# Prompt attention in two cache steps instead of four, and the prompt's output projection inside the last two cache steps

## What was changed

The prompt's heads are taken four in step 5 and four in step 6, with two buffers for the scores and the exponentials, so that neighbouring heads overlap. The output projection of the 256 prompt tokens is put into steps 7 and 8, four blocks in each, with its additions, squares, router products and part of its transposes. Its weights are loaded ahead of the last sample's V rather than behind it, and change slots with it. Behind the last step only the eight samples' projection is left: it uses their attention as the stationary operand in four column groups, sums the groups through a second product, and routes them by token. The first layer's route is only rewritten, not changed. In the ring, the second pair's gate weights now come ahead of the first pair's down weights; the former no longer wait for the projection, the latter wait for the samples' part.

```diff
-PROMPT_HEADS = [(), (), (), (), (), (0, 1), (2, 3), (4, 5), (6, 7)]
+PROMPT_HEADS = [(), (), (), (), (), (0, 1, 2, 3), (4, 5, 6, 7), (), ()]
+WO_STEPS = (7, 8)
...
-        s3 = region(0, 3 * P)
-        p3 = region(384, 3 * P)
+        s3, p3 = ([region(off, 3 * P) for off in two] for two in ((0, 1152), (384, 1536)))
...
-        mx3, rs3, ri3 = region(14842, 2), region(14844, 2), region(14846, 2)
+        mx3, rs3, ri3 = ([region(off + i, 2) for off in (14842, 15112)] for i in (0, 2, 4))
...
+        W_O = (4, 5)
         K_SLOT = [(4, 5), (6, 7), (1, 5), (4, 2), (3, 5), (6, 2), (4, 0), (6, 7)]
-        V_SLOT = [(0, 4), (6, 0), (6, 0), (4, 0), (7, 3), (1, 5), (3, 2), (4, 5)]
+        V_SLOT = [(0, 4), (6, 0), (6, 0), (4, 0), (7, 3), (1, 5), (3, 2), (1, 0)]
...
                 else:
                     sp.wait_ge(pv_out, NS)
-                load(0, DOWN0[layer], down, FT)
-                if layer == 1:
-                    sp.wait_ge(wo_out, KT)
-                load(1, GATE_ODD[layer], gate, KT)
+                    load(1, GATE_ODD[layer], gate, KT)
+                    sp.wait_ge(part_out, 4)
+                    load(0, DOWN0[layer], down, FT)
...
                     (pv_out, 5, load_v, 6, 0), (s_made, 24, load_v, 6, 1),
-                    (s_made, 26, load_v, 7, 0), (pv_out, 6, load_v, 7, 1),
-                    (pv_out, 6, load_w_o, 0, 0), (s_made, 28, load_w_o, 0, 1)):
+                    (s_made, 26, load_w_o, 0, 0), (pv_out, 6, load_w_o, 0, 1),
+                    (pv_out, 6, load_v, 7, 0), (s_made, 28, load_v, 7, 1)):
                 sp.wait_ge(ready, n)
...
+            def square_prompt(j):
+
+                act.wait_ge(wo_added, j + 1)
+                nc.scalar.activation(sqM[:, j, 0:NP_TOK], xT[:, j, 0:NP_TOK], ACT.Square).then_inc(sq_made, 1)
+                nc.scalar.activation(hT[:, j, 0:NP_TOK], xT[:, j, 0:NP_TOK], ACT.Copy, scale=gains[:, G_M + 1, j:j + 1])\
+                    .then_inc(hx_made, 1)
...
                 c = (s - 1) % 2
                 if prompt:
                     exp_prompt(prompt[0])
+                    exp_prompt(prompt[1])
+                if s == 7:
+                    act.wait_ge(k_stored, 80)
+                    act.wait_ge(stored, 64)
+                    square_prompt(0)
+                    square_prompt(1)
+                elif s == 8:
+                    square_prompt(3)
+                    square_prompt(4)
+                    square_prompt(5)
                 if s == 3:
                     keep_turned(7)
                     keep_parts(2, (PB[1], PB[2]))
...
-                for h in prompt[1:]:
-                    exp_prompt(h)
+                    exp_prompt(prompt[2])
+                    keep_po(prompt[0])
+                    scale_prompt(prompt[1])
+                    exp_prompt(prompt[3])
+                if s == 7:
+                    square_prompt(2)
+                elif s == 8:
+                    square_prompt(6)
+                    square_prompt(7)
                 act.wait_ge(pv_out, s)
...
+                    keep_pT(prompt[1])
+                    keep_po(prompt[1])
+                for h in prompt[2:]:
                     scale_prompt(h)
                     keep_pT(h)
                     keep_po(h)
-            act.wait_ge(k_stored, 80)
-            act.wait_ge(stored, 64)
-            square_and_root(2, sqM, wo_added, 0)
+            load_table(ACT.Sqrt)
+            act.wait_ge(part_out, 4)
+            nc.scalar.activation(parts[2][:, 0, :], PB[4][:, :], ACT.Copy).then_inc(part_kept, 1)
+            act.wait_ge(wo_added, KT + 1)
+            nc.scalar.activation(sqM[:, :, NP_TOK:T], xT[:, :, NP_TOK:T], ACT.Square).then_inc(sq_made, 1)
+            root_by_token(1)
 
...
+            def turn_tile(t):
+
+                t0, n = TILES[t]
+                for k in range(KT):
+                    last = tr(row_bank(1, t, k // 4)[0:n, (k % 4) * P:(k % 4 + 1) * P], hT[:, k, t0:t0 + n], ident)
+                return last
+
+            def turn_logits(t):
+
+                t0, n = TILES[t]
+                return tr(PB[2][0:n, t * by_token:t * by_token + 32 + NGRP + NE], lgT[0:32 + NGRP + NE, t0:t0 + n],
...
+            def attention_out(j):
+
+                if j == 0:
+                    pe.wait_ge(po_kept, H)
+                if j >= 2:
+                    pe.wait_ge(wo_added, j - 1)
+                for h in range(H):
+                    if j == 0 and h % 4 == 0:
+                        arrived(pe, "w_o", W_O[h // 4])
+                    last = mm(PB[j % 2][:, 0:NP_TOK], slot(W_O[h // 4], 4)[:, h % 4, j * P:(j + 1) * P], aT[:, h, 0:NP_TOK],
+                              start=(h == 0), stop=(h == H - 1))
+                last.then_inc(wo_out, 1)
+                if j:
+                    sum_and_route(1, sqM, j - 1)
...
                     project(2 * s + 2, first_half)
                 if prompt:
                     prompt_logits(prompt[0])
+                if s in WO_STEPS:
+                    attention_out(4 * (s - WO_STEPS[0]))
                 pe.wait_ge(pm_made, s)
                 wait_for(pe, att_made, s - 1)
                 tr(PB[5][0:H, 128:256], pmx, ident).then_inc(pm_turned, 1)
+                if prompt:
+                    prompt_logits(prompt[1])
+                if s in WO_STEPS:
+                    attention_out(4 * (s - WO_STEPS[0]) + 1)
                 if s == 3:
                     turn(7)
...
                 if prompt:
+                    prompt_logits(prompt[2])
                     prompt_turn(prompt[0])
-                for h in prompt[1:]:
-                    prompt_logits(h)
+                    prompt_values(prompt[0])
+                    prompt_logits(prompt[3])
+                if s in WO_STEPS:
+                    attention_out(4 * (s - WO_STEPS[0]) + 2)
                 pe.wait_ge(rs_made, s)
                 mm(PB[5][:, 264:272], ones, rsum, start=True, stop=True).then_inc(den_out, 1)
+                if s == NS:
+                    attention_out(KT - 1)
                 if s >= 2:
                     pe.wait_ge(ov_made, s - 1)
...
-                    prompt_values(prompt[0])
+                    prompt_turn(prompt[1])
+                    prompt_values(prompt[1])
+                    prompt_turn(prompt[2])
+                    prompt_values(prompt[2])
+                if s == WO_STEPS[0]:
+                    attention_out(3)
+                if s == NS:
+                    sum_and_route(1, sqM, KT - 1)
+                    pe.wait_ge(hx_made, HX + 2 * KT)
+                    turn_tile(0)
                 pe.wait_ge(ov_made, s)
                 pe.wait_ge(vec_own, s)
...
                         last.then_inc(vt_out, 1)
-                for h in prompt[1:]:
-                    prompt_turn(h)
...
-                    prompt_values(h)
                 if s < NS:
                     open_step(s + 1)
+                if prompt:
+                    prompt_turn(prompt[3])
+                    prompt_values(prompt[3])
+            pe.wait_ge(wo_added, KT)
+            turn_tile(1)
+            pe.wait_ge(lgT_made, 2)
+            turn_logits(0)
+            turn_logits(1)
             pe.wait_ge(att_made, NS + 1)
-            pe.wait_ge(po_kept, H)
+            for half in range(2):
+                for h in range(H):
+                    c = h % 4
+                    last = mm(PB[4 + half][32 * c:32 * c + 32, :], aT[:, h, T - 32:T],
+                              slot(W_O[h // 4], 4)[:, c, 512 * half:512 * (half + 1)],
+                              start=(h < 4), stop=(h >= 4), tile_position=(0, 32 * c))
+            last.then_inc(part_out, 1)
+            pe.wait_ge(part_kept, 8)
             for j in range(KT):
-                if j >= 2:
-                    pe.wait_ge(wo_added, j - 1)
-                for h in range(H):
-                    if j == 0 and h % 4 == 0:
-                        arrived(pe, "w_o", W_O[h // 4])
-                    last = mm(PB[j % 2][:, 0:T], slot(W_O[h // 4], 4)[:, h % 4, j * P:(j + 1) * P], aT[:, h, :],
-                              start=(h == 0), stop=(h == H - 1))
-                last.then_inc(wo_out, 1)
-                if j >= 2:
-                    sum_and_route(1, sqM, j - 2)
-                    turn_h(1, j - 2)
-            sum_and_route(1, sqM, KT - 2)
-            sum_and_route(1, sqM, KT - 1)
-            turn_h(1, KT - 2)
-            turn_h(1, KT - 1)
+                last = mm(PB[1][:, 256 + NS * j:256 + NS * (j + 1)], parts[2][:, j // 4, (j % 4) * P:(j % 4 + 1) * P],
+                          const("sum4"), start=True, stop=True)
+            last.then_inc(wo_out, 1)
+            pe.wait_ge(wo_added, KT + 1)
+            for k in range(KT):
+                mm(PB[2][0:NS, 2 * by_token + 32:2 * by_token + 32 + NGRP + NE], xT[:, k, NP_TOK:T], wr[:, 1, k, :],
+                   start=(k == 0), stop=(k == KT - 1))
+            pe.wait_ge(sq_made, 3 * KT + 1)
+            for k in range(KT):
```

(115 more changed lines are left out.)

4 lines of the change are left out of this document (1 added, 3 removed).

## The program it belongs to

```python
def moba_mixer(x, pos0, k_all, v_all, norm_g, w_q, q_g, w_o):
    q = (rms_norm(x, norm_g) @ w_q).reshape(bsz, t_len, N_HEADS, HEAD_DIM)    # 8 heads of 128
    q = partial_rope(rms_norm(q, q_g), pos0 + jnp.arange(t_len))
    o = moba_attend(q, pos0, k_all, v_all)     # prompt: causal over 256; sample: own key and 6 of 8 cache pages, 128 rows each
    return o.reshape(bsz, t_len, N_HEADS * HEAD_DIM) @ w_o                    # 1024 x 1024
...
    xp = xp + moba_mixer(xp, 0, k_p, v_p, *b_args)
    xs = xs + moba_mixer(xs, past, k_all_s, v_all_s, *b_args)
    xp = xp + hier_moe(xp, *m_args)            # RMSNorm, router (4 groups, 16 experts), top-2 experts
    xs = xs + hier_moe(xs, *m_args)
```

## The kernel as it stood

| | us |
|---|---|
| median of 3 runs (lowest to highest) | 1012.71 (1012.09 to 1016.75) |
| profiled execution, its own time | 1010.94 |
| span of its trace | 1009.2 |
| TensorE busy in the span | 925.3 (92%) |
| VectorE busy | 372.9 (37%) |
| ScalarE busy | 159.9 (16%) |
| DMA moved | 326.75 MB, 324 GB/s on the mean |

### Its profile

The page is one execution under the profiler, slowest core; times in us unless marked ns, Lnnn a source line. Parts: engine busy times, 40 slices in busy tenths (PEclk is TensorE's granted clock), DMA queues, the critical chain, the costliest instruction groups (busy, mean ns, idle before and its releaser), DMA issues.

```text
span 1009.2 us, 12482 instructions
## 1 busy us (share of the span) xinstructions
PE 925.3 (92%) x4255; PEld 505.0 (50%) x4255; DVE 372.9 (37%) x1799; ACT 159.9 (16%) x402; POOL 40.8 (4%) x61
## 2 busy tenths in 40 slices
PE   6999999999999989987999989775999999989997
PEld 5888888763444433433344333333674444444333
DVE  2143541022222222214597756788112221222113
ACT  2102001022000000002323220223313000000001
POOL 3000110000000000000000000000000000000000
PEclk9999999999999999999999998766899999999999
DMA  9912648029999999999679999998817989999992
GB/s 360 383 57 93 209 146 332 1 112 412 391 393 419 423 423 421 419 412 392 242 255 342 403 335 400 411 410 350 347 41 277 418 319 422 425 421 418 421 417 77
DMA packets 62783, 326.75 MB, mean 324 GB/s; under 512 B 6188, under 2 KB 6412, under 8 KB 51832
## 3 DMA queue, kind: packets, MB, share of 16 engines
q1 hardware_dynamic: 57392, 312.56, 77.3%
q0 software_dynamic: 4432, 11.10, 3.5%
q10 hardware_dynamic: 896, 2.30, 0.6%
HBM read 323.10 MB, written 6.52 MB: 327 GB/s over the span
## 4 chain that ended last, share of the span: by engine, by line
PE 72%; DMA 13%; DVE 9%; SPq 3%; issue 2%; ACT 2%; ACTq 0%; DVEq 0%; POOLq 0%
PE bank L1202 16%; PE bank L1027 12%; DMA ring<-in_moe_w_gate 10%; PE bank L1234 8%; PE bank L1347 7%; PE bank L1081 6%; PE bank L1178 4%; DVE ring L1808 4%; PE bank L1498 3%; SPq L465 3%; PE bank L1462 2%; DMA h_rows<-arena 2%; PE bank L1364 2%; PE bank L1022 1%; PE bank L1323 1%
## 5 line engine op out<-in xcount | busy, mean ns | idle before, releaser
L1202 PE MATMUL bank<-ring,arena 128*64 128x512 f32 x1024 | 230.8, 604 | 17.0 <-DMA ring<-in_moe_w_gate 14.0
L1202 PEld LDWEIGHTS bank<-ring,arena 128*64 128x64 f32 x1024 | 76.7, 139 | 161.0 <-issue 159.6
L1027 PE MATMUL bank<-arena,ring 128*128 128x264 f32 x512 | 120.4, 393 | 0.1
L1234 PE MATMUL bank<-ring,arena 128*64 128x512 f32 x512 | 113.4, 595 | 2.0 <-ACT arena L761 2.0
L1808 DVE CUSTOM_DVE_ANT_0 ring<-ring,bank 128x128 f32<-128x128 f32 x512 | 110.8, 280 | 8.4 <-PE bank L1364 7.0
L1027 PEld LDWEIGHTS bank<-arena,ring 128*128 128x128 f32 x512 | 96.8, 192 | 16.4
L1712 DVE TENSOR_TENSOR xT<-xT,bank 128x264 f32<-128x264 f32 x128 | 54.2, 428 | 123.2 <-PE bank L1178 122.1
L1347 PE MATMUL bank<-ring,arena 128*128 128x512 f32 x192 | 93.1, 635 | 1.2 <-ACT arena L880 1.2
L1234 PEld LDWEIGHTS bank<-ring,arena 128*64 128x64 f32 x512 | 36.2, 137 | 67.6 <-issue 65.2
L1178 PE MATMUL bank<-arena 128*128 128x264 f32 x256 | 67.1, 399 | 1.8 <-ACT arena L766 1.7
L1347 PEld LDWEIGHTS bank<-ring,arena 128*128 128x128 f32 x192 | 37.2, 202 | 52.5 <-issue 49.5
(11 more groups left out here) (255 smaller groups left out, 787.8 us busy)
## 6 DMA issues: line engine op xcount, KB each, us to landing
ring<-in_moe_w_gate SPq DMA_DIRECT2D x32, 2048.0 KB, 21.2
ring<-in_moe_w_up SPq DMA_DIRECT2D x28, 2048.0 KB, 18.1
ring<-in_moe_w_down SPq DMA_DIRECT2D x28, 2048.0 KB, 16.4
ring<-in_cache_k SPq DMA_DIRECT2D x64, 512.0 KB, 9.1
ring<-in_cache_v SPq DMA_DIRECT2D x64, 512.0 KB, 7.6
ring<-in_a_w_in SPq DMA_DIRECT2D x7, 2048.0 KB, 34.4
ring<-in_a_w_out SPq DMA_DIRECT2D x4, 2048.0 KB, 7.9
ring<-in_moe_w_up SPq DMA_DIRECT2D x8, 1024.0 KB, 9.6
```

The source lines that it names most:

```text
L1027: return mm(bank[:, 0:T], slot(base + k // 2, 2)[:, k % 2, j * P:(j + 1) * P], hT[:, k, :], start=(k == 0), stop=(k == KT - 1))
L1202: last = mm(bank[64 * e:64 * e + 64, :], hg[:, int(odd), k, CAP * e:CAP * (e + 1)], slot(base + e, KT)[:, k, :], start=(k == 0), stop=(k = ...
L1234: last = mm(PB[4 + half][64 * e:64 * e + 64, :], heT[:, f, CAP * e:CAP * (e + 1)], slot(down[0] + e, FT)[:, f, 512 * half:512 * (half + 1) ...
```

## Expected

VectorE's work on K and the DMA nearly fill steps 5 to 7; behind step 8 TensorE alone sets the pace. The sum -38 + 12 + 6 + 11 = -9 us gave 1003.5 us, between 992 and 1015.

## Measured

Slower: a run takes 0.52% more time than it did.

| | before | changed |
|---|---|---|
| median us (lowest to highest, 20 runs each) | 1011.08 (1005.4 to 1016.75) | 1015.76 (1012.74 to 1019.77) |
| ratio, 95% interval | | 1.0052 [1.0040, 1.0064] |
| span of the profiled execution, us | 1009.2 | 1014.8 |

The change made the kernel slower by half a per cent, where a gain of 9 us had been forecast. Both traces run alike up to the opening of step 5, at 633 us.

The account below looks back on a forecast made before the run.

Parts of the forecast that it names:

- the output projection's 38 us leave the end: Behind step 8, the output projection runs 38.2 us at full clock on TensorE; the change takes these off the end.
- steps 7 and 8 grow by 12: Steps 7 and 8: about 33 us of projection in, 14 us of heads out, half of 13.6 us gaps filled; 12 us growth.
- the samples' projection adds 11: Samples' projection, a chain of short products, copies and additions: estimated at 11 us.
- steps 5 and 6 take the four heads into their gaps: Steps 5 and 6: TensorE's gaps take the four heads, with an estimated growth of 6 us, bounded by VectorE.
- The price of a head: TensorE's cost of one prompt head: about 3.5 us by the trace's sum over its products.
- The ring was refilled nearly in time: Before the experts: the DMA's ring should be full again before they start, so the gain should reach the end.
- nearly idle: Behind step 8: TensorE alone sets the pace, and the DMA, with its ring full, is nearly idle.
- The way to slower that was named: Steps 7 and 8: clock stays 0.67, blocks take 5.3 us, both steps grow some 30 us, about 1020 us; slower 0.14.
- the first block's wait for its weights: Head of step 7, part of the slower way: the first projection block waits for the output weights.

## Looking back

### Why the prediction was wrong

The forecast was 1003.5 us, between 992 and 1015: the output projection's 38 us leave the end, steps 7 and 8 grow by 12, steps 5 and 6 by 6, the samples' projection adds 11. The kernel got slower, 1015.76 against 1011.08 us, ratio 1.0052 [1.0040, 1.0064].

**Main cause.** Four prompt heads in one cache step do not fit into TensorE's gaps. Steps 5 and 6 together went from 44.7 to 67.2 us, 22.5 us more where 6 were forecast, and this eats what the projection's move saves. Most of the growth hangs on the clock that TensorE was granted there, 0.69 and 0.65 on the mean: with its waits filled by idle products the clock was 1.00, and the two steps took 53.2 us, so 14.0 of the 22.5 us went away. That it is the heads was shown by taking one part at a time. With only the heads moved and the projection as before the kernel took 1028.44 us, so the rest of the change is worth 12.7 us. With half of the heads left out and everything else as changed it took 994.38 us, and the two steps took 48.8 us.

**The step that failed** is "steps 5 and 6 take the four heads into their gaps", with a growth of 6 us. It took TensorE's idle time, 14.1 us in both steps, for room: about what four heads need at the forecast's 3.5 us each. But these gaps were waits for a softmax that passes from TensorE to VectorE and ScalarE and back. In the traces TensorE's products stand in the order of the program; a head that stands behind such a wait can't go into it, and each new head brings waits of its own (three kinds, 0.6 to 2.0 us each). Idle time rose from 14.1 to 19.8 us beside 16.8 us of new work. The full clock did not turn the gaps into room either: with the waits filled, some 22 of the 53.2 us still went to waits and idle products, and what got shorter was the work. The price of a head was not the main error: the 16.8 us are 4.2 us a head, and the slowing of other products is in them.

**The clock made the heads dear.** In the changed kernel the clock granted to TensorE in steps 5 and 6 changes between 0.50 (1.2 GHz) and 1.00 (2.4 GHz). Two windows of it from step 5, 2 us each (busy us of TensorE first, clock third from the end):

```profile
640.00:642.00 2.00, 0.62 (x3) 0.62 (x4) 1.93 (x12) 0.64 (x3) 0.00 (x0) 0.50 1.03 424
...
648.00:650.00 2.00, 2.00 (x9) 1.21 (x12) 1.49 (x9) 0.88 (x3) 0.00 (x0) 0.50 1.03 410
```

The clock is at the lower level in a stretch with waits, and the dense products that follow still run at it. One product of a head's values (128x256 float32) in the same step, from the chain of waits, first while the clock was 0.50 and then while it was 1.00 (x2: its two records):

```profile
646.13 1.22 PE bank L1462 x2
...
656.86 0.70 PE bank L1462 x2
```

The clock fell four times in these two steps, at about 638.7, 659.2, 676.3 and 693.3 us by windows of 1 us, and no wait of TensorE in them was longer than 2.0 us. The Trainium skill, "TensorE: Matmul & The Clock Gate", section "A second HAM failure mode: psum-queue depth-cycling", tells of another kernel in which TensorE idles briefly between groups of products so often that the clock goes to and fro, and time is lost between the bursts. The trace agrees, with these four falls; but not every burst ran slowly, as the 0.70 us at 656.86 us shows.

When TensorE's waits were filled with idle products, the clock stayed at 1.00, the same work fell from 47.4 to about 30 us, steps 5 and 6 to 53.2 us together (8.5 over before, near the 6 forecast), and the time to 1003.25 us. At the low clock the 47.4 us alone are longer than the 44.7 us that both steps took before, so no order of the work could have kept the steps at that length; the 50.7 us of the forecast would have left 3.3 us for all waits. One other order was run: with the next query's broadcast put ahead of two heads, VectorE's new waits of 8.4 and 8.6 us only moved, and the time was 1013.91 us. That no order does better is not shown.

The low clock is not new: the kernel before had 0.77 and 0.66 in these steps. It seems to have cost less there, since two heads left the steps to VectorE (19.3 us busy of 22) and the DMA (412 and 409 GB/s). Filling the same kind of waits in the kernel before brought 4 to 5 us (1007.50 us), against 12.5 us in the changed kernel. But this comparison is not a clean one: the only trace of the kernel before with fillers, from its slowest execution, had a clock of 0.79 to 0.89 and no shorter step. With both filled, the changed kernel stands ahead by 2 us (by the ratios 0.9934 and 0.9958) to 4 us (by the medians), and their intervals overlap: whether the change is a gain at the full clock is not settled.

**What held.** Steps 7 and 8 grew by 14.0 us (12 forecast), but partly by luck. The forecast put 33 us of projection in, took 14 us of heads out and let half of 13.6 us of gaps be filled. Measured, TensorE's work there grew by 25.1 us rather than 19, and its idle time, which was 12.2 us and not 13.6, fell by 11.1 us rather than 6.8: two errors that cancel. The stretch from the last step to the experts lost 32.1 us (38 less 11, so 27, forecast): the samples' projection and routing took about 7.6 us rather than 11 (13.5 us from its start at 754.3 to the gathering of the first rows at 767.8, against 5.9 us for the routing before), and the gathering took 1.6 us less. The ring was refilled nearly in time: with the experts 4.5 us late, the span grew by 5.6 us; beside the remaining 1.1 us stand TensorE's waits for the experts' gate weights, 7.6 us in all against 6.3 before. Behind step 8 the DMA was not nearly idle, as the forecast read it (share 0.32 and 119 GB/s between 740 and 760 us), but nothing in its sum hung on that.

**The way to slower that was named**, at 14%, was a clock of 0.67 in steps 7 and 8, with 5.3 us for each block of the projection. These steps got 0.83 and 1.00. The first block did take 5.5 us, most of it at 0.50; the others took 3.5 to 3.7 us. The clock bit in steps 5 and 6, for which the forecast, with a head's price from rows at 0.66 to 0.77, named no such way. It also named the first block's wait for its weights: that block did not wait for them (0.5 us, for the last head's values to be copied).

### What to carry to other kernels

Idle time of an in-order engine is room only for work that can stand ahead of the wait; a further chain of the same kind brings its own waits, so count its length from one engine to the other and back, not its busy time. Read the granted clock of the step that is to take the work, and price the work at that clock: if the step's TensorE work at that price exceeds the step, no order of the work keeps the step at its length. Where TensorE must wait often in short bursts, idle products in its waits are a cheap test of what the clock costs; read the granted clock again to see whether they raised it.

### What the runs showed of the hardware that was not expected

About 17 us of useless products in steps 5 and 6 made the changed kernel 12.5 us faster: seven products of 128x256 float32 (L1462) were busy 7.5 us without them and 4.9 us with them. The clock fell to 0.50 although no wait of TensorE in these steps was longer than 2.0 us; in the kernel before, the longest waits there were 3.1 and 3.5 us. Idle products did not always hold the clock: in the kernel before with its waits filled, no wait in steps 5 to 8 was longer than 1.3 us, and the one trace still shows 0.79 to 0.89.
